# First norm of each layer by quarters, alternating with modulation and the first two w_in chunks

## The chip, the cores and the metric

The kernel runs on one core of a Trainium2 chip. The metric is the device time in microseconds, the median of several runs of one program.

## The reference, cut to what matters

Two layers are computed for 128 prompt tokens and 128 sample tokens of width 2048, with shared weights. For each layer:

```python
sh1, sc1, g1, sh2, sc2, g2 = modulation(cond, lp['w_mod'], lp['b_mod'])   # silu(cond) @ w_mod + b_mod, 6 x 2048 values
h = rmsnorm(x, lp['norm1_g']) * (1 + sc1) + sh1
a_q, a_k, a_v, b_q, b_k, b_v, c_q, c_k, c_v, f = project_in(h, lp['w_in'])  # h @ w_in, 4352 columns
...  # three attentions and a Fourier mix on these, gates, w_out, then a second norm and a mixture of experts
```

The norm of h in channels 512 q to 512 q + 511 needs only the same channels of sh1 and sc1, and the root mean square of the whole row. The product h @ w_in sums over all 2048 channels, and can take them 512 at a time.

## The kernel before

All weights come as units of 512 rows by 512 columns (1024 KB), laid out as four blocks of 128 rows. A chunk is 512 output columns, made of four units (`UPC`), the quarters of the 2048 rows. Both token tiles (`TILES` = 2, t = 0 prompt, t = 1 sample) use each unit. For precision each f32 unit in `raw_w` (four slots) is split in halves of two blocks into `high_w` by ACT (`split_high`, L600) and `low_w` by DVE (`split_low`, L967), each with two slots; PE then makes three matmuls per block and tile (L1570 to L1572), 24 for a unit, into one pair of PSUM banks for a chunk.

The engines run their own programs in order and meet at semaphores; the order of work is written out by hand on each. SP issues nearly all loads, in order, and waits for a free slot in that order.

The start: SP loads constants and x, then the modulation weights of chunks 0 to 7 (sh1 is 0 to 3, sc1 is 4 to 7): 32 units into the four slots `mod_w`, which lie in the memory of `high_w` and `low_w` (L419). PE multiplies each unit by the conditioning vectors (L1590). After each chunk DVE copies the sums (L1009), PE turns them (L1598) and DVE adds them into `mod` (L1015); the next chunk's first unit waits for that. Only after all eight chunks does the first norm run: DVE makes `scale_t` (L1042) and scales x to `normed`, 2048 columns of one tile at a time (L1052); for each of eight groups (tile t, quarter g) PE turns four blocks (L1619), DVE applies scale and shift into `full` (L1063), ACT makes `in_high` (L632) and DVE `in_low` (L1048). PE begins w_in when all eight are there (`norm_low`).

The w_in loop (`w_in_pair`) takes chunks in pairs, one after the other, and the first pair is written out ahead of the loop. Beside the splits DVE also forms part of the modulation of later stages from `in_mod_w`, one unit for two w_in units (L987, L988). SP loads the operands of the attentions (`operands`, with `hankel`, L474) between the first and the second chunk's loads. ACT copies each chunk out of PSUM to `proj` (`copy_proj`, L659). The second layer has the same code; its modulation was made during the first layer, so that `norm()` starts at once after the root mean square.

## Time and profile before

| what | value |
|---|---|
| median of 3 runs | 2757.36 us (2753.59 to 2758.99) |
| the profiled execution | 2758.9 us |
| its span | 2757.1 us |
| PE busy | 2547.7 us, 92% |
| DVE busy | 1927.2 us, 70% |
| ACT busy | 1280.7 us, 46% |
| mean granted TensorE clock | 0.938 |
| HBM traffic over the span | 250 GB/s |

The span runs from the first to the last instruction of the profiled execution; the rest of its time lies around it. Times in the rows are microseconds from the start of the span. PE's busy time counts pipelined matmuls whose ends are modelled, so the distance of two starts tells more than a duration.

### The profile page before, as it was taken

Reading aid. Unit: us, or ns where it says so; the run is one execution under the profiler, and the core shown is the slowest. Engines: PE = TensorE matmul, PEld = TensorE weight load, DVE = VectorE, ACT = ScalarE, POOL = GpSimd, SP = SyncE. Lnnn points to the kernel's source line nnn. Section 1 sums busy time; section 2 is a strip of 40 time slices with the busy share of each in tenths; the row PEclk is TensorE's granted clock in tenths of the full one; section 3 lists DMA queues with packets and bytes.
Section 4 is the critical chain, followed back from the end, with each engine's and each line's share of the span. In section 5 each row is a group of like instructions: output and inputs, shape, how many; then the busy total and the mean of one; then the engine's idle time right before and its main releaser. Section 6 shows DMA issues by size and latency. Waiting matters only on the chain. (4 is left out here: it accounts for less than half of the span.)

```text
span 2757.1 us, 34292 instructions
## 1 busy us (share of the span) xinstructions
PE 2547.7 (92%) x12002; PEld 1974.7 (72%) x12003; DVE 1927.2 (70%) x2481; ACT 1280.7 (46%) x1720; POOL 135.1 (5%) x134
## 2 busy tenths in 40 slices
PE   6699978999999998999978997799999998999997
PEld 1388744778888875788766884477888887877875
DVE  0599433667777764799889973366777776579987
ACT  1244233444443431788764432444444443277875
POOL 0000000210000000021000000022000000011100
PEclk7699997999999998999998998799999999799998
DMA  9888786656656556599876867555666666069985
GB/s 390 303 294 290 280 325 243 224 201 218 228 212 221 205 183 265 210 349 362 299 289 219 295 230 285 198 212 206 217 218 219 219 213 200 34 253 331 361 294 213
DMA packets 120244, 689.92 MB, mean 250 GB/s; under 512 B 25260, under 2 KB 31180, under 8 KB 41648
## 3 DMA queue, kind: packets, MB, share of 16 engines
q1 hardware_dynamic: 120112, 688.08, 68.8%
q8 instruction: 92, 1.51, 0.2%
q14 instruction: 40, 0.33, 0.0%
HBM read 683.58 MB, written 4.46 MB: 250 GB/s over the span
## 5 line engine op out<-in xcount | busy, mean ns | idle before, releaser
L967 DVE TENSOR_TENSOR low_w<-raw_w,high_w 128x1024 fp32r<-128x1024 f32 x904 | 1080.3, 1215 | 344.7 <-ACT high_w L600 336.0
L600 ACT ACTIVATE high_w<-raw_w 128x1024 fp32r<-128x1024 f32 x904 | 943.1, 1053 | 789.3 <-PE bank L1572 681.9
L1570 PE MATMUL bank<-high_w,in_high 128*128 128x512 f32 (+1 forms) x1600 | 623.7, 390 | 16.8 <-DVE low_w L967 16.8
L1571 PE MATMUL bank<-low_w,in_high 128*128 128x512 f32 (+1 forms) x1600 | 619.9, 387 | 0.0
L1572 PE MATMUL bank<-high_w,in_low 128*128 128x512 f32 (+1 forms) x1600 | 619.7, 387 | 0.0
L1570 PEld LDWEIGHTS bank<-high_w,in_high 128*128 128x128 f32 x1600 | 303.0, 189 | 89.5 <-issue 29.4
L1572 PEld LDWEIGHTS bank<-high_w,in_low 128*128 128x128 f32 x1600 | 302.9, 189 | 60.9
L1571 PEld LDWEIGHTS bank<-low_w,in_high 128*128 128x128 f32 x1600 | 303.1, 189 | 60.0
L1950 PE MATMUL bank<-high_w,win_high 128*128 128x512 f32 x512 | 210.0, 410 | 8.0 <-DVE win_low L1436 5.3
L1952 PE MATMUL bank<-high_w,win_low 128*128 128x512 f32 x512 | 201.4, 393 | 0.0
L1951 PE MATMUL bank<-low_w,win_high 128*128 128x512 f32 x512 | 201.3, 393 | 0.0
L1590 PE MATMUL bank<-mod_w,cond 128*32 128x512 f32 x1024 | 162.1, 734 | 37.6 <-DMA mod_w<-in_w_mod 30.7
L988 DVE SCALAR_TENSOR_TENSOR gate_mod_acc<-gate_mod_w,small,gate_mod_acc 128x512 f32<-128x512 f32 x240 | 179.7, 749 | 13.4 <-issue 4.6
L988 DVE SCALAR_TENSOR_TENSOR in_mod_acc<-in_mod_w,small,in_mod_acc 128x512 f32<-128x512 f32 x240 | 169.8, 749 | 12.2 <-issue 2.3
L2048 POOL TENSOR_SCALAR diag<-const,mod 128x128 f32<-128x128 f32 x64 | 72.8, 1154 | 1301.8 <-PE bank L1625 1022.5
L1950 PEld LDWEIGHTS bank<-high_w,win_high 128*128 128x128 f32 x512 | 97.3, 190 | 33.0 <-issue 12.0
L1951 PEld LDWEIGHTS bank<-low_w,win_high 128*128 128x128 f32 x512 | 97.4, 190 | 23.0 <-issue 3.8
L779 ACT ACTIVATE sig<-bank 128x512 f32<-128x512 f32 x64 | 34.8, 595 | 168.3 <-PE bank L1572 168.3
L1952 PEld LDWEIGHTS bank<-high_w,win_low 128*128 128x128 f32 x512 | 97.2, 190 | 21.2
L1009 DVE COPY mod_sums<-bank 128x512 f32<-128x512 f32 x32 | 22.1, 692 | 124.2 <-PE bank L1590 124.1
L1991 PE MATMUL bank<-high_w,hid_high 128*128 128x512 f32 x256 | 102.3, 400 | 7.0 <-DVE low_w L967 7.0
L1570 PE MATMUL bank<-high_w,merged_t_high 128*128 128x512 f32 x256 | 102.2, 399 | 2.8 <-DVE merged_t_low L1273 2.8
(237 smaller groups left out, 2931.4 us busy)
## 6 DMA issues: line engine op xcount, KB each, us to landing
mod_w<-in_w_mod SPq DMA_DIRECT2D x128, 1024.0 KB, 7.5
raw_w<-in_w_gate SPq DMA_DIRECT2D x128, 1024.0 KB, 6.0
raw_w<-in_w_exp_gate_up SPq DMA_DIRECT2D x128, 1024.0 KB, 5.4
raw_w<-in_w_in SPq DMA_DIRECT2D x64, 1024.0 KB, 5.4
raw_w<-in_w_exp_down SPq DMA_DIRECT2D x64, 1024.0 KB, 5.3
in_mod_w<-in_w_mod SPq DMA_DIRECT2D x32, 1024.0 KB, 7.2
gate_mod_w<-in_w_mod SPq DMA_DIRECT2D x64, 512.0 KB, 4.4
raw_w<-in_w_branch SPq DMA_DIRECT2D x32, 1024.0 KB, 4.8
```

The costliest lines, as they stand in the source:

```text
L600: act.activation(high_w[:, part, ks, 0:width], raw_w[:, slot, ks, 0:width], ACT.Copy).then_inc(high_ready, 1)
L967: dve.tensor_tensor(low_w[:, part, ks, 0:width], raw_w[:, slot, ks, 0:width], high_w[:, part, ks, 0:width].bitcast(F32), ALU.subtract).the ...
L988: return dve.scalar_tensor_tensor(acc, weights, row, acc, ALU.mult, ALU.add)
L1570: pe.matmul(out, highs[:, kk, t, :], high_w[:, part, k, 0:width], start=start, stop=False)
L1571: pe.matmul(out, highs[:, kk, t, :], low_w[:, part, k, 0:width], start=False, stop=False)
L1572: done = pe.matmul(out, lows[:, kk, t, :], high_w[:, part, k, 0:width], start=False, stop=stop)
L1590: done = pe.matmul(mod_bank[32 * k:32 * k + 32, :], cond[:, j * KB + k, :], mod_w[:, slot, k, :], start=j == 0, stop=j == UPC - 1)
L1950: pe.matmul(out, win_high[:, kk, :], high, start=kk == 0, stop=False)
L1951: pe.matmul(out, win_high[:, kk, :], low, start=False, stop=False)
L1952: done = pe.matmul(out, win_low[:, kk, :], high, start=False, stop=kk == NK - 1)
L1991: pe.matmul(out, hid_high[:, kk, z, :], high_w[:, part, k, :], start=first, stop=False)
L2048: done = pool.tensor_scalar(diag[:, i % 2, k * P:(k + 1) * P], ident, mod[:, l, 80 + g * KB + k, t:t + 1], None, ALU.mult)
```

## The change

The modulation chunks of the first layer are taken in the order 0, 4, 1, 5, 2, 6, 3, 7, so that two chunks complete a quarter of both sh1 and sc1. Their weights have four slots of their own (`start_mod_w`, in the memory of `proj` and of the attention operands), so that `high_w` and `low_w` are free beside them. After each quarter's modulation its part of the norm is made for both tiles, and one unit each of chunks 0 and 1 is multiplied, one quarter later. The two chunks use two pairs of banks at once. In the second layer the same order holds without the modulation. The operand loads of the first layer move behind the whole first pair, and wait for the last modulation unit, since they write into its slots; the small vectors move behind the pair too, and the `pick` matrix goes into `bg_raw` ahead of x. The second norm and the loop over later pairs stay as they are.

```diff
-    MOD_ORDER = [(0, c) for c in range(FIRST)] + [m for l in range(DEPTH) for s in STAGES for m in mod_stage(l, s)]
+    MOD_ORDER = [(0, c) for q in range(NCH) for c in (q, NCH + q)] + [m for l in range(DEPTH) for s in STAGES for m in mod_stage(l, s)]
...
+        start_mod_w = [place(f"start_mod_w{i}", [P, KB, COLS], at=a)
+                       for i, a in enumerate((region + 32768, region + 40960, mix, mix + 8192))]
...
+            sp.dma_start(bg_raw[:, :], io["pick"][0:36, :]).then_inc(pick_in, 16)
...
-            def mod_start(c):
-                load_mod(0, c)
-            at.rounds(sp, FIRST, mod_start)
-            sp.dma_start(proj[0:36, 0, 0:4 * P], io["pick"][0:36, :]).then_inc(pick_in, 16)
...
+            def start_quarter(q):
+                for c in (q, NCH + q):
+                    load_mod(0, c, start_mod_w)
+            start_quarter(0)
+            start_quarter(1)
+            def vectors():
...
+                def first_pair():
+
+                    for j in range(UPC):
+                        for h in range(2):
+                            load(unit("w_in", (h + l * IN_CHUNKS) * UPC + j))
+                        if l == 0:
+                            mod_unit(j, 0)
+                            if j + 2 < NCH:
+                                start_quarter(j + 2)
+                        elif j == 1:
+                            operands()
+                            mod_unit(0, 0)
+                            mod_unit(1, 0)
+                        elif j > 1:
+                            mod_unit(j, 0)
+                    if l == 0:
+                        vectors()
+                        sp.wait_ge(mod_used, UPC * FIRST)
+                        sp.wait_ge(pick_ready, 1)
+                        operands()
+
...
                 def w_in_pair(i):
+                    if at.first:
+                        first_pair()
+                        return
...
-                            if j % 2 and not (h == 0 and at.first):
+                            if j % 2:
                                 mod_unit(2 * h + j // 2, i)
-                        if h == 0 and at.first:
-                            operands()
-                            mod_unit(0, i)
-                            mod_unit(1, i)
...
-            def norm():
-
-                for i in range(2 * KB):
-                    t, g = i // KB, i % KB
...
+            def norm_quarter(g):
+
+                for i in range(TILES):
+                    t = i
...
                 def w_in_pair(i):
+                    if at.first:
+                        for q in range(UPC + 1):
+                            if q < UPC:
+                                norm_quarter(q)
+                            if q:
+                                split_high()
+                                split_high()
+                            elif l:
+                                mods_done()
+                        at.next("chunk")
+                        copy_proj.pair = l * LAYER_CHUNKS % 2
+                        copy_proj(0, COLS, 1)
+                        return
...
+            def norm_scale(l, which, g=None):
+
+                scale, gain = 48 * which + 16, 2 * l + which
+                a, b = (0, NK) if g is None else (g * KB, (g + 1) * KB)
                 dve.drain()
-                dve.scalar_tensor_tensor(scale_t[:, :, :], mod[:, l, scale:scale + NK, :], 1.0,
-                                         gains[:, gain, :].unsqueeze(2).broadcast_to([P, NK, 2]), ALU.add, ALU.mult)
-                def low(i):
-                    t, g = i // KB, i % KB
+                dve.scalar_tensor_tensor(scale_t[:, a:b, :], mod[:, l, scale + a:scale + b, :], 1.0,
+                                         gains[:, gain, a:b].unsqueeze(2).broadcast_to([P, b - a, 2]), ALU.add, ALU.mult)
+
...
+            def norm_quarter(l, g):
+
+                norm_scale(l, 0, g)
+                if g == 0:
+                    for t in range(TILES):
+                        scaled(t, 0, COLS)
+                for t in range(TILES):
+                    norm_group(l, 0, t, t, g)
+                if g + 1 < NCH:
+                    for t in range(TILES):
+                        scaled(t, (g + 1) * COLS, (g + 2) * COLS)
+                for t in range(TILES):
                     dve.wait_ge(norm_high, at.next("norm_low") + 1)
...
-            def mod_start(c):
-                mod_copy()
-                mod_store(0, c)
-            at.rounds(dve, FIRST, mod_start)
-            at.at["mod_unit"] = UPC * FIRST
-            dve.wait_ge(vectors_in, 16 * 4 * DEPTH)
...
-                norm(l, 0)
+                if l:
+                    root_mean_square()
+
+                def start_chunk(c):
+                    mod_copy()
+                    mod_store(0, c)
 
                 def w_in_pair(i):
                     unit_rows(i)
                     for d in range(DENSE):
+                        if at.first:
+                            for q in range(d and d + 1, min(d + 2, NCH)):
+                                if l == 0:
+                                    start_chunk(q)
+                                    start_chunk(NCH + q)
+                                norm_quarter(l, q)
...
+                if l == 0:
+                    at.at["mod_unit"] = UPC * FIRST
+                    dve.wait_ge(vectors_in, 16 * 4 * DEPTH)
...
+            def start_quarter():
+                for _ in range(2):
+                    mod_units(UPC, start_mod_w)
+                    mod_turn()
...
-                norm()
-                pe.wait_ge(norm_low, 2 * KB * (l + 1))
+                def quarter_units(pairs, q):
+                    pe.wait_ge(norm_low, 2 * KB * l + TILES * (q + 1))
+                    for pair in pairs:
+                        chunk_unit(in_high, in_low, q * KB, pair, COLS, q == 0, q == UPC - 1)
+
+                def first_pair():
+
+                    pairs = []
+                    for h in range(2):
+                        pairs.append(at.parity("chunk", 2))
+                        need(pe, chunk_read, at.next("chunk") - 1)
+                    for q in range(UPC):
+                        if l == 0:
+                            start_quarter()
+                        norm_quarter(q)
+                        if q:
+                            quarter_units(pairs, q - 1)
+                    quarter_units(pairs, UPC - 1)
```

On PE, at the end of the start in the first layer, these rows stood before: the last chunk's sums turned inside a loop, then the norm.

```order
L1598 MATMUL bank<-const,mod_sums 128x2 [waits mod_copied]
L1598 MATMUL bank<-const,mod_sums 128x2 x3
L112 REGISTER_ALU
L112 COMPARE_AND_BRANCH
L1619 MATMUL bank<-const,normed 128x128 [waits normed_ready,pick_ready]
L1619 MATMUL bank<-const,normed 128x128 x7
L1619 MATMUL bank<-const,normed 128x128 [waits norm_full]
L1619 MATMUL bank<-const,normed 128x128 x3
```

Now the turns of a quarter's sums are followed by the turns of that quarter's norm, and these by the first products; here for quarter 1, ahead of the products of quarter 0.

```order
L1651 MATMUL bank<-const,mod_sums 128x2 [waits mod_copied]
L1651 MATMUL bank<-const,mod_sums 128x2 x3
L1672 MATMUL bank<-const,normed 128x128 [waits norm_full,normed_ready]
L1672 MATMUL bank<-const,normed 128x128 x3
L1672 MATMUL bank<-const,normed 128x128 [waits norm_full,normed_ready]
L1672 MATMUL bank<-const,normed 128x128 x3
L1615 MATMUL bank<-high_w,in_high 128x512 [waits low_ready0,norm_low]
L1616 MATMUL bank<-low_w,in_high 128x512
```

Before, the first product stood behind the turns of all eight groups and of all eight chunks; it now stands behind four groups and four chunks. 48 products follow, then the eight units of the next two chunks.

On PE, in the second layer, the products of quarter 0 end and those of quarter 1 begin as follows.

```order
L1616 MATMUL bank<-low_w,in_high 128x512
L1617 MATMUL bank<-high_w,in_low 128x512
L1672 MATMUL bank<-const,normed 128x128 [waits norm_full,normed_ready]
L1672 MATMUL bank<-const,normed 128x128 x3
L1672 MATMUL bank<-const,normed 128x128 [waits norm_full,normed_ready]
L1672 MATMUL bank<-const,normed 128x128 x3
L1615 MATMUL bank<-high_w,in_high 128x512 [waits low_ready2,norm_low]
L1616 MATMUL bank<-low_w,in_high 128x512
```

Before, no norm turn stood between products; the turns of a later quarter now stand behind the products of an earlier one, on one engine.

On DVE, in the second layer, these rows stood before, from the last group of the norm to the first low halves.

```order
L1063 TENSOR_SCALAR full<-bank,scale_t,mod 128x128 [waits norm_turned]
L1063 TENSOR_SCALAR full<-bank,scale_t,mod 128x128 x3
L1048 TENSOR_TENSOR in_low<-full,in_high 128x4x128 [waits norm_high] x2
L975 COPY small<-cond 128x8
L967 TENSOR_TENSOR low_w<-raw_w,high_w 128x1024 [waits high_ready]
L987 TENSOR_SCALAR in_mod_acc<-in_mod_w,small 128x512 [waits dense_in0]
L987 TENSOR_SCALAR in_mod_acc<-in_mod_w,small 128x512
L967 TENSOR_TENSOR low_w<-raw_w,high_w 128x1024 [waits high_ready]
```

Now, from the end of quarter 0's splits to the next:

```order
L1000 TENSOR_TENSOR low_w<-raw_w,high_w 128x1024 [waits high_ready]
L1021 SCALAR_TENSOR_TENSOR in_mod_acc<-in_mod_w,small,in_mod_acc 128x512 x2
L1074 SCALAR_TENSOR_TENSOR scale_t<-mod,gains 128x8
L1087 TENSOR_SCALAR full<-bank,scale_t,mod 128x128 [waits norm_turned]
L1087 TENSOR_SCALAR full<-bank,scale_t,mod 128x128 x3
L1087 TENSOR_SCALAR full<-bank,scale_t,mod 128x128 [waits norm_turned]
L1087 TENSOR_SCALAR full<-bank,scale_t,mod 128x128 x3
L1078 TENSOR_SCALAR normed<-x,small 128x512 x2
L1105 TENSOR_TENSOR in_low<-full,in_high 128x4x128 [waits norm_high] x2
L1000 TENSOR_TENSOR low_w<-raw_w,high_w 128x1024 [waits high_ready]
L1020 TENSOR_SCALAR in_mod_acc<-in_mod_w,small 128x512 [waits dense_in1]
```

The scale, both groups, the next quarter's scaling and the lows of a quarter now stand between the splits of one pair of units and the next.

## Rows read from the trace of the kernel before

**Rows 1.** The page: granted TensorE clock in 40 equal slices of the span

```profile
PEclk7699997999999998999998998799999999799998
```

**Rows 2.** Busy time by stage: stretch, its length, busy us (instructions), clock, DMA share, GB/s

```profile
60.00:80.00 20.00, 15.72 (x84) 4.84 (x80) 1.71 (x4) 0.00 (x0) 0.00 (x0) 0.67 1.01 421
110.00:120.00 10.00, 3.03 (x12) 1.83 (x10) 9.36 (x24) 4.28 (x7) 0.00 (x0) 0.50 0.82 244
130.00:140.00 10.00, 10.00 (x46) 8.29 (x45) 9.63 (x13) 3.75 (x4) 0.00 (x0) 1.00 0.90 311
```

**Rows 3.** Timeline of SP, the operand loads: start, duration, what

```profile
97.58 11.89 SPq L474 DMA_DIRECT2D hankel<-in_na_rpb  x4
```

**Rows 4.** Timeline, modulation: start, duration, instruction, idle before and its releaser

```profile
14.83 1.94 PE L1590 MATMUL bank<-mod_w,cond 128*32 128x512 f32 x8 [7.54 <-DMA mod_w<-in_w_mod]
...
32.15 1.06 PE L1590 MATMUL bank<-mod_w,cond 128*32 128x512 f32 x8 [0.60 <-DMA mod_w<-in_w_mod]
...
52.03 1.93 PE L1590 MATMUL bank<-mod_w,cond 128*32 128x512 f32 x8 [1.42 <-DMA mod_w<-in_w_mod]
54.04 0.69 DVE L1009 COPY mod_sums<-bank 128x512 f32<-128x512 f32 x1 [8.71 <-PE bank L1590]
...
54.78 1.87 PE L1598 MATMUL bank<-const,mod_sums 128*128 128x2 f32 x8 [0.81 <-DVE mod_sums L1009]
```

**Rows 5.** Timeline from the last modulation chunk to the first w_in product

```profile
93.86 1.05 PE L1598 MATMUL bank<-const,mod_sums 128*128 128x2 f32 x8 [0.81 <-DVE mod_sums L1009]
...
100.30 1.94 PE L1619 MATMUL bank<-const,normed 128*128 128x128 f32 x8 [5.38 <-DVE normed L1052]
101.49 1.36 DVE L1063 TENSOR_SCALAR full<-bank,scale_t,mod 128x128 f32<-128x128 f32 x4 [1.34 <-PE bank L1619]
102.77 1.27 DVE L1052 TENSOR_SCALAR normed<-x,small 128x2048 f32<-128x2048 f32 x1
...
118.65 0.69 DVE L1048 TENSOR_TENSOR in_low<-full,in_high 128x512 fp32r<-128x512 f32 x1 [0.17 <-ACT in_high L632]
...
119.52 1.23 DVE L967 TENSOR_TENSOR low_w<-raw_w,high_w 128x1024 fp32r<-128x1024 f32 x1
120.84 0.88 DVE L987 TENSOR_SCALAR in_mod_acc<-in_mod_w,small 128x512 f32<-128x512 f32 x2
...
120.90 0.77 PE L1570 MATMUL bank<-high_w,in_high 128*128 128x512 f32 x1 [5.97 <-DVE low_w L967]
```

**Rows 6.** Timeline, products of the first chunk at the two clocks

```profile
124.02 0.63 PE L1571 MATMUL bank<-low_w,in_high 128*128 128x512 f32 x1
...
124.45 0.63 PE L1572 MATMUL bank<-high_w,in_low 128*128 128x512 f32 x1
...
130.20 0.39 PE L1571 MATMUL bank<-low_w,in_high 128*128 128x512 f32 x1
...
130.43 0.39 PE L1572 MATMUL bank<-high_w,in_low 128*128 128x512 f32 x1
...
133.01 1.42 DVE L988 SCALAR_TENSOR_TENSOR in_mod_acc<-in_mod_w,small,in_mod_acc 128x512 f32<-128x512 f32 x2
```

**Rows 7.** Timeline, second layer: the norm's scale and the first product

```profile
1441.15 0.19 DVE L1042 SCALAR_TENSOR_TENSOR scale_t<-mod,gains 128x32 f32<-128x32 f32 x1 [1.23 <-ACT small L625]
...
1463.22 0.77 PE L1570 MATMUL bank<-high_w,in_high 128*128 128x512 f32 x1 [5.97 <-DVE low_w L967]
```

**Rows 8.** Busy time by stretch, around steps of the clock

```profile
126.00:128.00 2.00, 2.00 (x8) 1.55 (x8) 2.00 (x3) 1.06 (x1) 0.00 (x0) 0.77 0.46 193
1010.00:1016.00 6.00, 1.19 (x6) 0.65 (x4) 4.88 (x6) 1.06 (x1) 0.00 (x0) 0.87 0.73 235
1468.00:1470.00 2.00, 2.00 (x9) 1.63 (x8) 2.00 (x3) 1.06 (x1) 0.00 (x0) 0.91 0.66 279
```

**Rows 9.** Loads of w_mod to 100 us, then of w_in from 130 us: issue to landing

```profile
DMA to landing us min/median/max: 5.2/7.8/14.7
...
DMA to landing us min/median/max: 3.8/5.1/7.8
```

More of the change, by code:

```diff
@@ new lines, in scaled, with norm_group @@
+            def scaled(t, a, b):
+                dve.tensor_scalar(normed[:, t, a:b], x[:, t, a:b], rstd[:, t:t + 1], None, ALU.mult).then_inc(normed_ready, 1)
+            def norm_group(l, which, i, t, g):
+                n = at.next("norm_group")
+                dve.wait_ge(norm_turned, n + 1)
+                dve.drain()
+                for k in range(KB):
+                    kk = g * KB + k
+                    dst = by_token_t[:, kk, t, :] if which else full[:, i % 2, k * P:(k + 1) * P]
+                    done = dve.tensor_scalar(dst, turn_banks[i % 2][:, k * P:(k + 1) * P],
+                                             scale_t[:, kk, t:t + 1], mod[:, l, 48 * which + kk, t:t + 1], ALU.mult, ALU.add)
+                done.then_inc(norm_full, 1)
@@ L1552, in _, with chunk_unit @@
             at = Cursor()
+            def chunk_unit(highs, lows, first, pair, width, starts, stops):
+                part, slot = at.parity("unit", SPLIT_SLOTS), at.parity("unit", RAW_SLOTS)
+                at.next("unit")
+                u = at.next(f"split{slot}")
+                for k in range(KB):
+                    if k % HALF == 0:
+                        pe.wait_ge(low_ready[slot], u * HALVES + k // HALF + 1)
+                    for t in range(TILES):
+                        out = banks[2 * pair + t][:, 0:width]
+                        pe.matmul(out, highs[:, first + k, t, :], high_w[:, part, k, 0:width], start=starts and k == 0, stop=False)
+                        pe.matmul(out, highs[:, first + k, t, :], low_w[:, part, k, 0:width], start=False, stop=False)
+                        done = pe.matmul(out, lows[:, first + k, t, :], high_w[:, part, k, 0:width], start=False, stop=stops and k == KB - 1)
+                    if k % HALF == HALF - 1:
+                        done.then_inc(unit_used, 1)
             def chunk(highs, lows, first_block, blocks, width=COLS, bias=None):
@@ L1558, in chunk, with mod_units @@
                 for j in range(blocks // KB):
[L1559 to L1574 removed]
+                    chunk_unit(highs, lows, first_block + j * KB, pair, width, j == 0, j == blocks // KB - 1)
                     if j == 2 and bias is not None:
                         bias(pair)
[L1578 removed]
+            def mod_units(units, slots=None):
                 for _ in range(units):
@@ L1589, in mod_units @@
                     for k in range(KB):
-                        done = pe.matmul(mod_bank[32 * k:32 * k + 32, :], cond[:, j * KB + k, :], mod_w[:, slot, k, :],
+                        done = pe.matmul(mod_bank[32 * k:32 * k + 32, :], cond[:, j * KB + k, :],
+                                         slots[slot][:, k, :] if slots else mod_w[:, slot, k, :],
                                          start=j == 0, stop=j == UPC - 1)
@@ L1626, in route_logits, with norm_group, norm_quarter @@
                 return done
+            def norm_group(i, t, g):
+                n = at.next("norm_group")
+                need(pe, norm_full, n - 1)
+                for k in range(KB):
+                    done = turn(turn_banks[i % 2], k * P, normed[:, t, (g * KB + k) * P:(g * KB + k + 1) * P])
+                done.then_inc(norm_turned, 1)
+            def norm_quarter(g):
+                for t in range(TILES):
+                    pe.wait_ge(normed_ready, at.next("norm") + 1)
+                    norm_group(t, t, g)
             def norm(mods=0, routes=False):
@@ L1794, in gate_bias @@
                 def gate_bias(pair, b):
+                    if b == 0 and l == 0 and at.first:
+                        pe.wait_ge(pick_ready, 1)
                     if b == 0:
```

93 lines of the change are left out of this document (24 added, 69 removed).

## The prediction

> **What bounds the kernel now.** I read the page's slices first, then the busy time by stage, then the timeline of the stretches that the change touches, and last the landing times of the loads. The page's clock row [rows 1] shows TensorE furthest below full clock in slices 1 and 2 (7 and 6 tenths), the start; slices 7, 25, 26 and 35 lie in stages that the change leaves alone. The stage table [rows 2] tells three regimes apart. At 60 to 80 us the transfers run at 421 GB/s and PE is idle between them: one 1,048,576-byte unit of modulation weights takes 2.49 us at that rate. At 110 to 120 us VectorE is busy 9.36 of 10 us, PE 3.03. From 130 us PE is busy all the time, with VectorE at 9.63 of 10 close behind. So the start is bound by DMA, the norm by VectorE, and the w_in product by PE. Whatever moves the end of the first pair of w_in chunks moves everything behind it, since PE does not idle after it.
>
> **Reference points.** In the first layer the first w_in matmul starts at 120.90 [rows 5]. A matmul starts every 0.427 us at half clock and every 0.227 us at full clock [rows 6]. The pair has 192 of them. The clock came back 6.0 us after the start (0.77 over 126 to 128 puts the step at 126.9) [rows 8], 14 matmuls in; 178 x 0.227 = 40.4 more gives an end at 167.3. In the second layer [rows 7, 8]: start 1463.22, step at 1468.36, 12 + 180 matmuls, end 1509.2.
>
> **Term 1, a quarter of products.** The change cuts the pair in four: two units, 48 matmuls, 10.9 us at full clock. Before each block except the fourth, PE has only turned blocks or waited. The rows show the clock falling 3.2 us after PE's last work (0.87 over 1010 to 1016, last work ended at 1011.2) and coming back 6.0 and 5.1 us after products began (126.9 and 1468.36) [rows 8], 14 and 12 matmuls in. Thirteen at 0.20 us more are 2.6 us. A block is 13.5 us. VectorE has 4 x 1.22 of low halves and 0.88 + 3 x 1.41 of products beside it [rows 5, 6], 10 us: it keeps ahead.
>
> **Term 2, second layer.** The mod values are there, so only the order changes. Before, scale_t at 1441.15 to the first matmul at 1463.22 is 22.1 us [rows 7], eight groups of the norm and the first split. After, only two quarters (four groups) stand ahead. By parts: two small scalings and the copy of cond 0.8; turn to VectorE's start 1.2 (100.30 to 101.49); two groups 2 x 1.36; scalings of the next quarter 2 x 0.33 (a quarter of 1.28 each); lows 2 x 0.69; a second quarter of 0.2 + 2 x 1.36 + 0.66 + 1.38; split to first matmul 1.4 (119.52 to 120.90) [rows 5]. Sum 13.1, so products start 9.0 us sooner. Then comes the catch. PE takes the turns of quarter 2 only after the products of quarter 0, and VectorE, which has finished its splits some 4 us earlier, waits for those turns with the splits of the next two units queued behind them. PE in turn waits for those splits. That gap is 1.2 + 2.7 + 0.66 + 1.38 + 1.4 = 7.4 us, and 6.7 in the last quarter, which has nothing more to scale. The pair then takes 13.1 + 13.5 + 7.4 + 13.5 + 6.7 + 13.5 + 10.9 = 78.6 us from scale_t, where it took 1509.2 - 1441.15 = 68.0: **+10.6 us**.
>
> **Term 3, first layer.** The first two chunks of modulation are as before, and quarter 0 of the norm then keeps PE some 5 us (0.3 + 2 x 0.33 and the turns of two groups), in which the four slots absorb the transfers but for 0 to 1.2 us (I take 0.6). The fourth chunk's last unit ended at 52.03 + 1.93 = 53.96 [rows 4], now 54.6. From there to the products, by [rows 4, 5]: copy 0.69, turn 1.05, norm turns to VectorE 1.2, two groups 2.7, scalings 0.66, lows 1.38, split to matmul 1.4, with 0.3 of small steps between them: 9.4. Products start at 64.0 instead of 120.9. But each later quarter is a chain, because four slots hold four units only: the block of 13.5 us is longer than 4 x 2.49, so the queue stands still until PE uses the first slot. After the block: one unit 1.06 [rows 4], its successor's landing 3.8 (the least that a single w_in load shows; mod_w's own least is 5.2 in a full queue [rows 9]; I take 3.8 since the queue is empty then), three more at 2.49, the last unit 1.06, then the 9.4 again: 22.9 us, and 22.2 in the last. The Trainium skill (DMA: Bandwidth & Descriptors, Anatomy of one DMA) fits a transfer, on another engine's queue, as about 2.0 us plus the bytes over 436 GB/s. By that a unit lands after 4.4 us, the first layer loses 2 x 0.6 of its gain, and the forecast would be 1.2 us later; the loads of this trace show less for one alone and more for a full queue, so the row is kept.
>
> So 64.0 + 13.5 + 22.9 + 13.5 + 22.2 + 13.5 + 10.9 = 160.5 against 167.3: **-6.8 us**. VectorE's wait for the small vectors ahead of the norm moves behind the product and is in this sum.
>
> **Terms at nothing.** The operand loads (hankel: 11.89 us of issue [rows 3]) move behind the first pair's loads and behind the last modulation unit. By the chain unit 32 is used near 127, the six loads ahead land by about 141, hankel some 8 us later; the load of the ninth w_in unit lands near 153 and is wanted near 157. The cover is 4 us; if it is gone, that much is added. The ACT copies of both chunks fall into the next unit's 5.45 us. The start loop's removal saves branches that the full DMA queue hid.
>
> **Sum.** -6.8 + 10.6 = +3.8 us. The profiled execution took 2758.9 with a span of 2757.1; it lies 1.5 above the median 2757.36. Made against its own time the forecast is 2762.7, against the median **2761.2**. Its own range is 2757 to 2766: the landing at 5.2 instead of 3.8 adds 2 x 1.4; a turn at full clock may take 0.8 instead of 1.2, in four gaps -1.6; PE's catching up between 0 and 1.2 is +-0.6; the clock's return after 5.1 or 6.0 us shifts five blocks by 0.2 each way.
>
> **Rivals.**
> - *Clock stays up (ends faster).* The place is the gap ahead of five blocks (three in the first layer, two in the second). If the turns and modulation units in it keep the clock, 5 x 2.6 = 13.0 us come back: 2748. It decides where a gap's real idle is under the 3.2 us that the one clean fall took. Against it: the norm stretch of before has turns all through and stays at 0.50 [rows 2], and the gaps are 7 us with PE idle for about 5. The Trainium skill (TensorE: Matmul & The Clock Gate, HAM oscillation — how this bites in real kernels) warns of this very pattern, short blocks of products with a wait between them, each of which starts cold; by that rule this rival would give nothing back.
> - *Modulation quarters at half clock (slower).* In the start stretch the clock swings: a unit took 1.93 and a turn 1.87 where another took 1.05 [rows 4, 5]. If it is down in each quarter after the first: first unit 0.9, last unit 0.9, turn 0.8, three times, makes 7.8; with the landings at 5.2, 2.8 more: up to 2772, likely 2766.
> - *The queue never stands.* If transfers went on through the products, unit 32 would land at 14.8 + 37 x 2.49 [rows 4] = 107, and the first layer would gain 26 instead of 7: 107 + 1.1 + 8.7 + 13.5 + 10.9 = 141, so 2742. The four slots speak against it.
> - *Falls only sometimes.* The clock drops in two or three of five gaps: 2753 to 2757.
> - *No overlap at all* (the change would not do what it says) is ruled out by the order on PE, where products stand between the quarters.
>
> **How the numbers follow.** About 0.2% (5.5 us) is what a measurement tells from no change: below 2751.9 is faster, above 2762.9 slower. Forecast 0.52 (0.37 within, 0.15 slower); clock stays up 0.15 (0.13 faster, 0.02 within); half clock 0.22 (0.20 slower, 0.02 within); queue never stands 0.03 (faster); falls only sometimes 0.08 (0.06 within, 0.02 faster). That makes 0.18 faster, 0.47 the same, 0.35 slower. The range runs from the clock rival's 2748 to 2770.
>
> **What would show it.** Right: first product of the pair near 64 us; three gaps of PE near 23 us in the first layer with DMA share well under 1 in them; first product of the second layer some 13 us after its scale_t; two gaps near 7 us there, ended by VectorE's low halves, with the clock at 0.50 at each block's start; end of the first layer's pair near 160, of the second layer's near 78.6 us after scale_t, 10 later than before. Wrong: full clock at the blocks' starts, a second-layer gap under 4 us, DMA at 1.0 through the product blocks, or an idle PE in the second pair of w_in chunks, which would be the operand loads.

## The result, and the profile after

The changed kernel takes 2770.51 us (median of 7 executions, 2765.20 to 2773.59) against 2755.79 us (7 executions, 2752.81 to 2758.99): ratio 1.0049, 95% interval 1.0040 to 1.0059. It is slower by half a per cent. The forecast was 2761.2 with a range of 2748 to 2770: the sign of the sum was right, its size was not, and the time lies 0.5 us above the range. As a ratio to the 2757.36 us that it was made against, the range ends at 1.0046, which lies inside the interval. The profiled execution after has a span of 2769.3 us at a granted clock of 0.935; before they were 2757.1 and 0.938.

Three instants cut both traces at the same work. They are ScalarE's copy of the second w_in chunk out of the banks, in either layer, and VectorE's reciprocal ahead of the second layer's norm. Timeline of the kernel before, start and duration in us:

```profile
168.54 1.06 ACT L659 ACTIVATE proj<-bank 128x512 f32 x2
...
1439.75 0.17 DVE L1033 RECIPROCAL small<-small 128x2 f32<-128x2 f32 x1
...
1510.45 1.07 ACT L659 ACTIVATE proj<-bank 128x512 f32 x2
```

The same three in the timeline of the changed kernel:

```profile
164.44 1.07 ACT L683 ACTIVATE proj<-bank 128x512 f32 x2
...
1441.06 0.17 DVE L1066 RECIPROCAL small<-small 128x2 f32<-128x2 f32 x1
...
1522.93 1.07 ACT L683 ACTIVATE proj<-bank 128x512 f32 x2
```

The first layer's pair is 4.1 us sooner. The reciprocal comes 1.3 us later, so 5.4 us went between the two, in stages whose code is the same but for the loads that moved into them. From reciprocal to second copy it was 70.7 us and is 81.9: 11.2 us more. The rest of the span is 0.3 us shorter.

The page's clock row after, in 40 slices, answers to [rows 1]:

```profile
PEclk7799888999999997999988998899999999699998
```

Each slice is 69 us, so the start and the first pair lie in slices 1 to 3, and the norm and first pair of the second layer in the last 12 us of slice 21 and in slice 22. Slice 2 is a tenth higher than before and slice 21 a tenth lower. Slices 5, 6, 16 and 35 are a tenth lower and 7 and 26 a tenth higher, in stages that the change leaves alone.

**First layer.** Busy time by 20 us of the changed kernel (stretch, length, PE, PEld, DVE, ACT, POOL busy and instructions, granted clock, DMA share, GB/s), to hold against [rows 2]:

```profile
60.00:80.00 20.00, 15.21 (x68) 11.23 (x72) 13.07 (x21) 5.05 (x6) 0.00 (x0) 0.76 0.54 222
80.00:100.00 20.00, 10.36 (x76) 3.72 (x64) 6.68 (x18) 2.67 (x4) 0.00 (x0) 0.84 1.00 407
100.00:120.00 20.00, 17.98 (x85) 12.41 (x85) 10.27 (x13) 2.38 (x3) 0.00 (x0) 0.82 0.55 217
120.00:140.00 20.00, 11.88 (x57) 5.17 (x58) 7.96 (x18) 5.05 (x6) 0.00 (x0) 0.60 1.01 424
```

The resource that was full from end to end is now used in turns: where PE multiplies, the transfers run at half rate, 222 GB/s; where they run at 407 to 424, PE works for half of the time. PE's timeline of the same stretch, with the idle time before an instruction in brackets:

```profile
64.79 0.76 PE L1615 MATMUL bank<-high_w,in_high 128*128 128x512 f32 x1 [5.78 <-DVE low_w L1000]
...
78.11 3.64 PE L1642 MATMUL bank<-start_mod_w,cond 128*32 128x512 f32 x32
...
84.20 1.06 PE L1642 MATMUL bank<-start_mod_w,cond 128*32 128x512 f32 x8 [0.58 <-DMA start_mod_w<-in_w_mod]
...
91.56 1.07 PE L1642 MATMUL bank<-start_mod_w,cond 128*32 128x512 f32 x8 [0.98 <-DMA start_mod_w<-in_w_mod]
...
101.20 0.77 PE L1615 MATMUL bank<-high_w,in_high 128*128 128x512 f32 x1 [5.78 <-DVE low_w L1000]
...
115.03 3.64 PE L1642 MATMUL bank<-start_mod_w,cond 128*32 128x512 f32 x32
...
138.53 0.77 PE L1615 MATMUL bank<-high_w,in_high 128*128 128x512 f32 x1 [5.10 <-DVE low_w L1000]
```

A block of 48 products runs from 64.79 to 78.11, the next from 101.20 to 115.03, so the gaps are 23.1 and 23.5 us. Four modulation units that landed meanwhile follow at once; the fifth was issued at 79.24, when the first slot came free, and begins at 84.20. Least, median and longest time from issue to landing for the modulation weights from 76 to 100 us, and what SyncE waited for up to 150 us (total, times, longest):

```profile
DMA to landing us min/median/max: 4.8/12.5/17.5
```

```profile
SPq L421 <- PE bank L1642: 97.6, 28, 23.1
```

The queue stood for up to 23.1 us until PE gave back a slot.

**Second layer.** Timeline of the changed kernel:

```profile
1442.70 0.17 DVE L1074 SCALAR_TENSOR_TENSOR scale_t<-mod,gains 128x8 f32<-128x8 f32 x1
...
1455.98 0.77 PE L1615 MATMUL bank<-high_w,in_high 128*128 128x512 f32 x1 [6.02 <-DVE low_w L1000]
...
1469.87 1.04 PE L1672 MATMUL bank<-const,normed 128*128 128x128 f32 x8
1470.58 2.83 DVE L1087 TENSOR_SCALAR full<-bank,scale_t,mod 128x128 f32<-128x128 f32 x8 [5.58 <-PE bank L1672]
...
1476.68 0.77 PE L1615 MATMUL bank<-high_w,in_high 128*128 128x512 f32 x1 [5.77 <-DVE low_w L1000]
...
1497.01 0.77 PE L1615 MATMUL bank<-high_w,in_high 128*128 128x512 f32 x1 [5.51 <-DVE low_w L1000]
```

This is the chain that was forecast. VectorE stands 5.58 us until PE has finished its block and made the turns (`turn` into the banks, L1672); then PE stands 5.77 us until VectorE has made the norm and the low halves. Each engine waits while the other works, and the first product of each block takes 0.77 us, the length it has at half clock.

### The profile page after: what moved, and what is told of

The parts are those of the page before. It is cut to its first block and busy times, and to the rows that moved or that the text cites. A ratio compares the mean times of both kernels' runs of the same rounds, so it can differ in the third digit from the quotient of the medians.

```text
span 2769.3 us, 34167 instructions
## 1 busy us (share of the span) xinstructions
PE 2555.4 (92%) x12002; PEld 1980.5 (72%) x12003; DVE 1925.8 (70%) x2499; ACT 1279.0 (46%) x1720; POOL 134.9 (5%) x134
## 5 line engine op out<-in xcount | busy, mean ns | idle before, releaser
L1021 DVE SCALAR_TENSOR_TENSOR in_mod_acc<-in_mod_w,small,in_mod_acc 128x512 f32<-128x512 f32 x240 | 169.8, 749 | 13.1 <-issue 2.1
L1642 PE MATMUL bank<-mod_w,cond 128*32 128x512 f32 x768 | 120.0, 723 | 14.3 <-DMA mod_w<-in_w_mod 9.9
L812 ACT ACTIVATE sig<-bank 128x512 f32<-128x512 f32 x64 | 34.8, 595 | 168.3 <-PE bank L1617 168.3
```

The costliest lines, as they stand in the source:

```text
L1021: return dve.scalar_tensor_tensor(acc, weights, row, acc, ALU.mult, ALU.add)
L1642: done = pe.matmul(mod_bank[32 * k:32 * k + 32, :], cond[:, j * KB + k, :], slots[slot][:, k, :] if slots else mod_w[:, slot, k, :], start ...
```

## Experiments

Each kernel was timed beside the kernel before on one chip, in three sessions after the first result, whose medians of the kernel before are 2756.25 (kernels 1 to 4), 2753.91 (5 to 7 and the changed kernel again) and 2754.41 us (the others). The table joins the times to the stretches of each profiled execution: A from the start to the second copy of the first pair, B from there to the reciprocal, C from there to the second copy of the second pair, D from there to the last reciprocal of the program. B1 is the first part of B, to ScalarE's last copy into `br_high` in the first layer, which ends the Fourier mix and the attentions. Where an expectation gives a time from scale_t to the second copy, its number is C, which starts 1.4 to 1.6 us earlier, at the reciprocal.

| kernel | median us | ratio to before (95%) | A | B | of it B1 | C | D |
|---|---|---|---|---|---|---|---|
| before | 2755.79 | | 168.5 | 1271.2 | 310.8 | 70.7 | 1236.2 |
| before, again | 2755.10 | 1.0009 (0.9998 to 1.0019) | 168.3 | 1273.4 | 311.5 | 71.1 | 1230.5 |
| changed | 2770.51 | 1.0049 (1.0040 to 1.0059) | 164.4 | 1276.6 | 313.9 | 81.9 | 1235.9 |
| changed, again | 2765.81 | 1.0048 (1.0034 to 1.0061) | 162.4 | 1275.7 | 315.2 | 79.4 | 1234.1 |
| 1, first layer only | 2753.58 | 0.9988 (0.9977 to 0.9999) | 163.7 | 1273.1 | 313.2 | 70.4 | 1231.3 |
| 2, second layer only | 2764.99 | 1.0039 (1.0024 to 1.0054) | 168.1 | 1266.3 | 310.1 | 79.4 | 1237.0 |
| 3, turns ahead | 2756.67 | 1.0002 (0.9992 to 1.0012) | 165.1 | 1274.3 | 315.0 | 69.7 | 1237.6 |
| 4, fifth buffer | 2760.15 | 1.0015 (1.0002 to 1.0027) | 156.8 | 1274.6 | 312.3 | 80.4 | 1234.0 |
| 5, unit by unit | 2730.19 | 0.9917 (0.9901 to 0.9933) | 140.7 | 1277.0 | 316.3 | 70.6 | 1232.3 |
| 6, filler | 2757.13 | 1.0016 (1.0008 to 1.0025) | 167.0 | 1274.7 | 312.6 | 75.2 | 1230.0 |
| 7, 3 and 4 together | 2749.41 | 0.9982 (0.9972 to 0.9992) | 158.2 | 1274.7 | 312.9 | 69.7 | 1234.5 |
| 8, loads moved | 2755.47 | 1.0006 (0.9991 to 1.0022) | 165.0 | 1273.1 | 311.0 | 71.1 | 1230.6 |

### 1 and 2: each layer alone

Kernel 1 is the changed kernel, with norm, loads and products of the second layer in the order of before. Shown is the condition; the rest of the edit brings back the old code for that layer:

```diff
-                    if at.first:
+                    if at.first and l == 0:
```

> The quarters are kept in the first layer; the second layer's norm, first w_in pair and loads go back to the order of before. Theory T (each layer's price is local, the rest is where the clock falls in stages whose code is the same): the first layer's pair ends 4 us sooner than in the kernel before, the second layer's pair takes the 68 us after scale_t that it took before, and the time lies 2 to 8 us under before if nothing comes from between, up to 2 us over it if the 5 us lost between the pairs come back: against the changed kernel 11 us less. Theory R (the first layer's change itself costs something later on in every run, by its moved loads): the 5 us between the end of the first layer's fourier stage and the second layer's norm are lost here too, and the time is 1 to 3 us over before. Theory C (the second layer's quarters cost little, the loss is the first layer's): about 10 us over before.

Kernel 2 is the kernel before, with the first pair and the norm by quarters in the second layer (again the condition alone):

```diff
+                    if at.first and l:
```

> The kernel before, with the quarters in the second layer alone. T: scale_t to the end of the pair takes 79 us instead of 68, gaps of PE of 5.5 to 7 us ahead of the third and fourth block, nothing else changes: 11 us over before, 2767. R: the same 11 us, and no loss in the first layer's stages after 500 us. C: within 3 us of before.

The first layer alone is 0.12% faster, the second alone 0.39% slower. A and C fall where they were expected: 163.7 and 70.4 in the one, 168.1 and 79.4 in the other. So theory C is out: the loss is the second layer's. But 0.9988 and 1.0039 make 1.0027 together, and the whole change reads 1.0048: the parts leave some 6 us over, which neither shows alone. The three intervals taken together allow about as much, so this alone proves no interaction. Theory R is not settled here: the first kernel's time is under before, not over it.

### 3: the turns two quarters ahead

```diff
+                    if l:
+                        norm_quarter(0)
+                        norm_quarter(1)
+                        for q in range(UPC):
+                            if q + 2 < UPC:
+                                norm_quarter(q + 2)
+                            quarter_units(pairs, q)
+                        return
```

> The changed kernel; in the second layer PE takes the turns of quarter q+2 before the products of quarter q, so VectorE never waits for turns that are queued behind a block. T (VectorE's wait for the turns makes the gaps): no wait on norm_turned over 1 us, the gaps of PE shrink from 5.8 and 5.5 us to what VectorE's own work of a quarter leaves, about 2 us, the clock stays up in some of them; scale_t to the end of the pair 67 to 70 us instead of 79; the time 9 to 13 us under the changed kernel, about level with before. Rival (VectorE's work alone makes the gaps, 15.7 us a quarter against a block of 13): the gaps shrink by less than 2 us each, the time falls by 3 us or less.

C is 69.7 us instead of 81.9, and the time is level with before, 0.0047 in the ratio under the changed kernel. PE's blocks in the timeline of this kernel:

```profile
1454.28 0.77 PE L1615 MATMUL bank<-high_w,in_high 128*128 128x512 f32 x1 [0.85 <-DVE low_w L1000]
...
1469.49 0.47 PE L1615 MATMUL bank<-high_w,in_high 128*128 128x512 f32 x1 [1.55 <-DVE low_w L1000]
...
1484.43 0.47 PE L1615 MATMUL bank<-high_w,in_high 128*128 128x512 f32 x1 [3.78 <-DVE low_w L1000]
```

and VectorE's wait for the turns from 1440 to 1512 us in the same kernel (in the changed one 12.1 us over three waits, from 1440 to 1530):

```profile
DVE full L1087 <- PE bank L1672: 1.1, 1, 1.1
```

One edit of eight lines on PE's queue takes the 11 us back. What is left of the gaps, 1.55 and 3.78 us of idle time, ends with VectorE's low halves. The second is nearly twice the 2 us that were expected, and only 1.7 us less than in the changed kernel. From the end of a block to the next the gaps are 2.6 and 3.9 us, where they were 6.8 and 6.5; that is 6.8 of the 12.2 us, and the rest is the clock. The blocks behind both start at full clock (0.47), though in the second it fell 0.6 us after the start (0.50 from 1486 to 1488). The second layer's loss was the place of the turns in PE's queue, not the cutting into quarters.

### 4: a fifth buffer

```diff
-                       for i, a in enumerate((region + 32768, region + 40960, mix, mix + 8192))]
+                       for i, a in enumerate((region + 32768, region + 40960, mix, mix + 8192, mix + 16384))]
```

The semaphores and the counting of the slots follow it.

> The changed kernel with five buffers instead of four for the start's modulation weights, so that one unit more of the next quarter lands while PE multiplies. T (the gaps of the first layer are the landings of the units that had no buffer): each of the two gaps of 23 us is 2.5 us shorter, the pair ends 5 us sooner, and the time is 5 us under the changed kernel, if the stages behind leave it. Rival (the gap is set by VectorE's and PE's chain of modulation and norm): gaps the same within 0.5 us, time the same.

PE's timeline of this kernel:

```profile
76.99 3.64 PE L1646 MATMUL bank<-start_mod_w,cond 128*32 128x512 f32 x32
...
97.57 0.76 PE L1619 MATMUL bank<-high_w,in_high 128*128 128x512 f32 x1 [5.77 <-DVE low_w L1004]
...
110.92 3.64 PE L1646 MATMUL bank<-start_mod_w,cond 128*32 128x512 f32 x32
...
131.11 0.76 PE L1619 MATMUL bank<-high_w,in_high 128*128 128x512 f32 x1 [5.51 <-DVE low_w L1004]
```

The gaps are 20.6 and 20.2 us, where the changed kernel has 23.1 and 23.5: 2.5 and 3.3 less, for one 2.49 us unit more under the block. A is 7.7 us shorter than in the changed kernel's first profile, 5.7 than in its second; the gaps give 5.8 of it. The time is 0.0034 lower in the ratio, 9 us, against 5 expected. The gap is set by landings that had no buffer; the rival is out.

### 5: one unit between single chunks of modulation

In the first layer PE takes a norm quarter or a single modulation chunk, then 24 products, and SyncE's order follows. The second layer is as before.

```diff
-            start_quarter(0)
-            start_quarter(1)
+            load_mod(0, 0, start_mod_w)
+            load_mod(0, NCH, start_mod_w)
...
+                    chunks = [c for q in range(1, NCH) for c in (q, NCH + q)]
+                    for u in range(2 * UPC):
+                        load(unit("w_in", u % 2 * UPC + u // 2))
+                        if u % 2 == 0:
+                            mod_unit(u // 2, 0)
+                        if u < len(chunks):
+                            load_mod(0, chunks[u], start_mod_w)
```

> The second layer as in the kernel before; in the first layer a single unit of w_in stands between single chunks of modulation, so that PE's block is 24 matmuls (5.5 to 10 us) and not 48, and the four buffers are freed sooner. T (the queue stands still because a block is longer than four units take to land): DMA share 0.9 or more up to 115 us, the last modulation unit lands near 114 instead of 138, the pair ends at 138 to 146 against 167.3, and the time is 22 to 30 us under before (2726 to 2734). Rival (at half clock the blocks and the quarter's norm are as long as the landings, so the queue stands still all the same): the pair ends at 150 to 160 and the time is 8 to 17 us under before.

2730.19 us, 0.83% under before and faster than both kernels. Busy time of this kernel by stretch:

```profile
60.00:80.00 20.00, 16.66 (x101) 10.51 (x94) 11.59 (x24) 4.68 (x6) 0.00 (x0) 0.91 1.02 422
80.00:100.00 20.00, 17.98 (x100) 12.12 (x103) 12.98 (x25) 3.66 (x5) 0.00 (x0) 0.91 1.01 419
100.00:120.00 20.00, 15.89 (x105) 8.96 (x98) 9.17 (x14) 2.01 (x2) 0.00 (x0) 0.96 1.01 422
```

DMA is full throughout, and beside it PE has 16 to 18 us of work in 20. The last modulation unit starts at 115.86 (forecast 114 for its landing), A is 140.7, 27.9 us sooner than before. Some of it is lost at once. Timeline of this kernel, SyncE's load of the ninth w_in unit and PE's wait in the second pair:

```profile
128.28 2.47 SPq L414 DMA_DIRECT2D raw_w<-in_w_in  x2
...
143.74 0.50 PE L1644 MATMUL bank<-high_w,in_high 128*128 128x512 f32 x1 [2.10 <-DVE low_w L1005]
```

Eight loads of small vectors and nine of operands stand ahead of that unit in SyncE's queue. The prediction gave this cover 4 us; with the pair ending 24 us sooner than in the changed kernel it is gone: PE stands idle for 2.10 us within the second pair, and for 0.93 us ahead of it, at 138.63.

### 6: filler in the gaps

Six products more of `ident` by a slice of x, into a bank that nobody reads, in each of the second layer's two gaps (each stands in the trace as two instructions):

```diff
+                        if l and q > 1:
+                            for _ in range(6):
+                                pe.matmul(banks[4][:, :], ident, x[:, 0, 0:COLS], start=True, stop=True)
```

> The changed kernel with six more matmuls (identity by a slice of x, into a bank that nobody reads) in each of the two gaps of the second layer, ahead of the third and the fourth block: they change no output and only keep TensorE at work. T (a block that starts behind an idle gap pays about 2.6 us at half clock): the blocks behind the fillers start at full clock and each takes 10.9 us; scale_t to the end of the pair is shorter by 3 to 5 us than the changed kernel's 81.9. Rival (the clock falls in the gap's remaining idle time in spite of them): the pair takes the same or up to 1 us more.

PE's timeline of this kernel:

```profile
1470.46 5.32 PE L1739 MATMUL bank<-x,const 128*128 128x512 f32 x12
1476.40 0.47 PE L1615 MATMUL bank<-high_w,in_high 128*128 128x512 f32 x1 [0.62 <-DVE low_w L1000]
1487.37 1.04 PE L1672 MATMUL bank<-const,normed 128*128 128x128 f32 x8
...
1493.93 0.47 PE L1615 MATMUL bank<-high_w,in_high 128*128 128x512 f32 x1 [0.37 <-DVE low_w L1000]
```

The second block runs from 1476.40 to 1487.37, 10.97 us, where in the changed kernel it ran from 1476.68 to 1490.47, 13.79. So a block behind an idle gap pays 2.8 us for the clock (forecast 2.6). C is 75.2 against 81.9 and 79.4, 6.7 and 4.2 less, where 3 to 5 less than 81.9 had been expected. The ratio is 0.0032 under that of the changed kernel beside it, 8.7 us; the pair explains 4 to 7 of it.

### 7: fifth buffer and turns ahead together

> The fifth buffer and PE's turns two quarters ahead together. T (the two gains lie in different layers and add up, 7.7 us and 12.2 us in the two pairs by the traces of each alone): the first pair's second copy near 156.8, scale_t to the second pair's second copy near 69.7, and 15 to 20 us under the changed kernel, 3 to 8 under before. Rival (what comes sooner in the first layer is given back in the stages between): level with before, within 2 us.

A is 158.2, C 69.7, and the time 2749.41: 16.4 us under the changed kernel beside it, 4.5 under before. In C the gain is that of kernel 3, in A 1.4 us less than that of kernel 4. In the time they add up only in part: the ratio falls by 0.0066, where the two kernels alone gave 0.0047 and 0.0034, so some 4 us are missing, about what the intervals allow.

### The changed kernel again, 8, and the kernel before again

> The changed kernel once more, unaltered, for a second profiled execution. T: the two pairs cost the same as in the first (first pair's second copy about 164.4, scale_t to the second layer's second copy 81.9 us, each within 1 us), while the stages between them, 164 to 1441 us, which lost 5.4 us against before in the first profile, come out anywhere within 5 us of before, since only the clock's falls there move. R (the first layer's change itself costs those 5 us): they are lost again, within 1 us.

> The kernel before with one part of the change alone: the eight loads of small vectors and the first layer's operand loads (caches, lambda, hankel) are issued behind the first w_in pair's loads instead of ahead of and amid them, and VectorE scales sub_g behind the w_in stage. Asked is where 4 to 7 us come from that all eight profiles with the new start show between the first pair's second copy and the second layer's norm (1273 to 1277 us against 1266 and 1271 with the old start). Theory L (the moved loads cause it): the pair ends at 162 to 168, and the stretch takes 1273 us or more; the time is level with before. Theory P (it comes from how the pair hands over, not from the loads): the stretch takes 1266 to 1271 and the time is 0 to 5 us under before, by what the pair gains.

Kernel 8's edit of the kernel before (`vectors()` holds its eight small loads):

```diff
                         if h == 0 and at.first:
-                            operands()
+                            if l:
+                                operands()
                             mod_unit(0, i)
                             mod_unit(1, i)
+                    if at.first and l == 0:
+                        vectors()
+                        operands()
```

> The kernel before, unaltered, for a third profile of the old start. If the old start's stretch between the first pair's second copy and the second layer's norm is really shorter, it takes 1266 to 1272 us here too; if the two profiles so far were lucky, 1273 to 1277. The pair itself ends within 1 us of 168.5, scale_t to the second pair's second copy takes 70.7 within 1 us.

The second profile of the changed kernel has A 2.0 and C 2.5 us shorter than the first, more than the 1 us that was expected. The clock makes the latter: products began at half clock in all six blocks of either profile, but it came back 4.7 to 6.2 us into a block in the first and 3.0 to 5.2 us in the second, 0.9 to 3.0 us sooner. Busy time from 1460 to 1462 us, first in the first profile, then in the second:

```profile
1460.00:1462.00 2.00, 2.00 (x6) 1.63 (x5) 1.91 (x3) 0.00 (x0) 0.00 (x0) 0.50 0.96 406
```

```profile
1460.00:1462.00 2.00, 2.00 (x11) 1.65 (x10) 1.81 (x4) 0.00 (x0) 0.00 (x0) 1.00 0.43 70
```

B took 1275.7 us there, 4.5 more than in the first profile of the kernel before, as theory R had it. But the kernel before, again, took 1273.4, where its first profile had 1271.2 and kernel 2, with the same start, 1266.3. So one start's B spreads over 7 us. Kernel 8 took 1273.1, which is theory L's band by 0.1 us, but level with the kernel before beside it, so B alone tells nothing of the moved loads. Eight executions with the new start lie between 1273.1 and 1277.0, mean 1275.1, three with the old one have 1270.3: some 5 us more, about as large as the spread of the three.

B1, a cut chosen with all traces at hand, separates them. ScalarE's last copy into `br_high`, in the kernel before and then in the changed one:

```profile
479.30 0.38 ACT L692 ACTIVATE br_high<-bank 128x256 fp32r<-128x256 f32 x1 [1.87 <-PE bank L1768]
```

```profile
478.32 0.38 ACT L725 ACTIVATE br_high<-bank 128x256 fp32r<-128x256 f32 x1 [3.69 <-PE bank L1847]
```

It comes 310.1 to 311.5 us after the second copy in the four executions in which the first layer's norm and products have the old order, kernel 8 among them with 311.0, and 312.3 to 316.3 us after it in the eight with the new order, 3.1 us later in the mean and with no overlap. So 3 of the 5 us come with the new order and not with the moved loads alone. In the changed kernel all of it lies behind the w_in stage, which takes 141.1 us in either kernel; in kernels 3, 4, 5 and 7 that stage holds 0.8 to 1.7 us of it. From the end of w_in to that copy it is 169.0 to 170.4 us in the four and 170.4 to 173.8 in the eight, 2.4 us more in the mean, and the granted clock is 0.85 or 0.86 in the four and 0.81 to 0.85 in the eight. Busy time of this stretch, before and after:

```profile
309.65:479.30 169.65, 138.29 (x958) 79.08 (x957) 56.66 (x146) 53.55 (x175) 0.00 (x0) 0.86 0.81 308
```

```profile
305.54:478.32 172.78, 143.17 (x958) 80.39 (x957) 56.64 (x146) 53.53 (x175) 0.00 (x0) 0.83 0.79 302
```

The rest of B differs from one execution to the next. Busy time of one stage of it, at fixed times, first in the kernel before, then in the changed one, then in its second profile:

```profile
1060.00:1080.00 20.00, 16.37 (x125) 8.17 (x122) 6.99 (x20) 0.00 (x0) 0.00 (x0) 0.95 1.00 390
```

```profile
1060.00:1080.00 20.00, 17.34 (x96) 9.47 (x93) 7.08 (x20) 0.00 (x0) 0.00 (x0) 0.66 0.97 367
```

```profile
1060.00:1080.00 20.00, 16.38 (x131) 7.95 (x129) 8.36 (x24) 0.00 (x0) 0.00 (x0) 0.99 1.01 405
```

The same code has a clock of 0.95, 0.66 and 0.99. What sets where the clock falls in these stages, and why the new order should shift it to the worse in B1, no run here shows; it stays open.

## Why the prediction was right, and where it failed

**Term 1, a block of 13.5 us.** Right: 13.3 and 13.8 us in the first layer, 13.9 and 13.8 in the second, with the clock back 4.7 to 6.2 us after the start (3.0 to 5.2 in the second profile). Kernel 6 prices the clock's part at 2.8 us a block.

**Term 2, second layer +10.6.** Right, and for the reason given. Scale_t to the first product took 13.3 us (forecast 13.1), the gaps 6.8 and 6.5 (7.4 and 6.7; the turns ran at full clock, 1.04 us). Measured +11.2 in the first profile and +8.7 in the second. Kernel 3 shows the mechanism by taking it away; its 12.2 us include some clock, which came back with the shorter gaps.

**Term 3, first layer -6.8.** Right in kind, and 2.7 us too large in the first profile: products at 64.79 (64.0), gaps of 23.1 and 23.5 (22.9 and 22.2; the terms of the first add up to 22.8). The first gap's figure came out right by two errors. The fifth unit landed 4.8 us or more after its issue, not 3.8, which cost 1 us; from the last unit's end, 92.63, to the products it took 8.6 us, not 9.4. The row for a lone w_in load had been chosen over those of modulation loads; those had 5.2 at least. The Trainium skill (DMA: Bandwidth & Descriptors, Anatomy of one DMA) has a fit for another engine's queue, by which an estimate is 4.4; that was nearer to the 4.8 of this trace. The last gap was no shorter than the first, because part of its turns ran at half clock (1.30 us at 130.32, 1.95 at 131.48). The second profile has -6.1, within 1 us of the forecast, but that is the best of them: kernels 1, 3 and 6 have the same first layer, and over the five executions A is 162.4 to 167.0, mean 164.5, against 168.3 in the three with the old start. So the term is -3.8 where -6.8 was forecast.

**The step that failed** is the sentence under what bounds the kernel: that whatever moves the end of the first pair moves everything behind it. In the changed kernel it holds to the end of w_in, 141.1 us after the second copy as before. Behind it come stages in which PE waits, and B was 5.4 us longer in the first profile after. With means over all profiles of either kernel (kernel 2 counted for the old start and for D), the account is: A -4.9, B +5.9, C +9.7, D +0.4, together 11.1 us, against 11.9 and 14.7 us between the medians. The sum of the forecast had A and C, 4.8 by these means where it said 3.8, and nothing for B. By all executions with the same code in the layer, A is -3.8 and C +9.5 (70.8 without quarters, 80.3 with them): the first term was 3.0 too large and the second 1.1. More than half of the error is thus no mis-sized term but a missing one. B1 holds 3 us of it, with a lower granted clock in the stages behind w_in; the rest is within the spread of B, and why the clock is lower is not found. The range's upper end was built from the rivals of the first layer and held nothing for it either.

**Terms at nothing.** PE had no idle time in the second pair of the first profile: the cover held. It was thin, as said; kernel 5 used it up.

**Rivals.** *Clock stays up* and *falls only sometimes* did not happen in the changed kernel: all twelve blocks of its two profiles that follow a gap begin with a product of 0.76 or 0.77 us. The warning of the Trainium skill (TensorE: Matmul & The Clock Gate, HAM oscillation — how this bites in real kernels) agrees with this trace, 0.50 from 1460 to 1462. What the first rival rests on, that TensorE at work in the gap keeps the clock, happened in kernel 6, where both blocks behind fillers began at full clock. *Modulation quarters at half clock* gave nearly the right time (2766 to 2772), but mostly for a wrong reason: in the changed kernel units of 1.93 us occur (121.09 and 123.47) and wait for landings anyway, and half clock cost 1 us, in the last gap's turns. In part it is real: in kernel 6 the last unit, the turn and the norm's turns of the first gap ran at half clock (1.93, 1.86 and 1.95 us), and that gap took 25.1 us. *The queue never stands* was no outcome of this change, but kernel 5 made it happen and gained 27.9 us in A where the rival had said 26.

**The signs to look for.** One was written wrongly. "DMA share well under 1" belongs to the product blocks (0.54 and 0.55), not to the gaps, where it is 1.00: the working had it right, the sign had not.

## What to carry to other kernels

Where two engines hand work back and forth, look in each queue for what stands behind a long block: moving the few small instructions that the other engine needs ahead of the block was worth 12 us here and adds no instruction. Overlap only pays while the resource that sets the end stays full: a block between loads must be shorter than what the buffers hold, here 24 products for four slots and not 48. A gain in one stage is not yet a gain at the end: cut the trace at fixed points, and profile the unchanged kernel more than once, before a few microseconds are put down to a cause. Where the whole stretch is too noisy, a shorter one can tell (3 us in B1 here).

## What the runs showed of the hardware that was not expected

Small loads can hold up SyncE for microseconds each. SyncE's timeline of the changed kernel has 0.43 us for an operand load at 140.69, but 1.86 to 3.18 us for seven of the eight small vectors from 122 to 138 us, with the DMA share at 1.01. A full DMA alone does not do it: the kernel before issued the same eight from 84.44 us on in 0.35 to 0.44 us each, with the DMA share at 1.00, and kernel 5 the first four in 0.43 and the last three in 2.13, at 1.03 and 1.01. More loads had been issued shortly ahead of the slow ones; whether that is the cause no run shows.

```profile
126.64 2.11 SPq L461 DMA_DIRECT2D router_b<-in_b_router_expert  x1
...
140.69 0.43 SPq L469 DMA_DIRECT2D cache_a<-in_cache_attn_v  x1
```

And stages of the same code, behind the same start, differ by up to 7 us of 1270 from one profiled execution to the next (B, 1266.3 to 1273.4). The granted clock of the same 20 us was 0.66 in one execution of the changed kernel and 0.99 in the other.
